# RWKV scan of a hybrid layer: four matrix levels as a TensorE loop, the values' products in front of it, one mask buffer per group

### What does this kernel compute?

```python
def step(S, inp):
    k_t, v_t, w_t, kk_t, a_t = inp[:5]
    s_kk = jnp.einsum("...vk,...k->...v", S, kk_t)
    S = S * w_t[..., None, :] - s_kk[..., :, None] * (kk_t * a_t)[..., None, :] + v_t[..., :, None] * k_t[..., None, :]
    if need_out:
        return S, jnp.einsum("...vk,...k->...v", S, inp[5])
    return S, None

S, out = lax.scan(step, S0, xs)      # 256 context tokens, then 512 latent tokens, 8 heads of 64 x 64 state
```

### What was edited?

TensorE's program for the levels 2, 4, 8 and 16 becomes one loop that runs four times (`pe.Fori(0, last)`), with a body that holds X for both lanes and Y for both lanes. As one program text serves all four rounds, the waits inside it cannot count up: four new semaphores for each lane (`mask_in`, `inverse_in`, `turned_in`, `product_in`) are waited for at 1 and then cleared by TensorE. The products of the values (`of_values`), which stood between X and Y of the first level, stand in front of the loop. `lm` has one buffer for each lane in place of five, and GpSimd makes the masked copy of a level once TensorE has read that of the level before. The last level stays outside the loop, with the counting semaphores. The arithmetic is the same.

```diff
--- before.py
+++ after.py
@@ -1005,7 +1005,7 @@
         qt, kt, ti, td, xd = (each(n, [P, PAIRS, C]) for n in ("qt", "kt", "ti", "td", "xd"))
         at, bt, vv, ro = (each(n, [P, PAIRS, C]) for n in ("at", "bt", "vv", "ro"))
         rr, uu, tm = (each(n, [P, PAIRS, C]) for n in ("rr", "uu", "tm"))
-        lm = each("lm", [P, len(LEVELS), PAIRS, C])
+        lm = each("lm", [P, PAIRS, C])
 
 
         run = each("st_run", [P, PAIRS, C])
@@ -1038,15 +1038,18 @@
             return [Turns(sem(f"rws_{name}{g}"), [names(u) for u in lanes[g]]) for g in range(2)]
 
 
-        pe_s = steps("pe", lambda u: ["Q", "K", "V", f"X{LEVELS[0]}", "M", f"Y{LEVELS[0]}"]
+        pe_s = steps("pe", lambda u: ["Q", "K", "V", "M", f"X{LEVELS[0]}", f"Y{LEVELS[0]}"]
                      + [x + str(s) for s in LEVELS[1:] for x in ("X", "Y")]
                      + (["A", "R", "U"] if u in lanes[1] else ["R", "A", "U"]) + (["B", "O"] if u.out else ["S"]))
         dve_s = steps("dve", lambda u: ["tt_m", "td", "ti"] + ["bt"] * u.out + ["mt"] + ["at"] * u.out
-                      + [x + str(s) for s in LEVELS[:-1] for x in ("ti", "td")] + ["td_half", "td_end"]
+                      + [f"ti{s}" for s in LEVELS[:-1]] + [f"td{LEVELS[-2]}", "td_half", "td_end"]
                       + ["share"] * bool(u.boundary) + ["s1", "s2"] * (not u.out) + ["share"] * (u.boundary == 0) + ["run", "fwd"] * (u.boundary is not None))
-        act_s = steps("act", lambda u: ["lt", "qt", "kt", "v"] + [f"x{s}" for s in LEVELS] + ["r", "u"] + ["out"] * u.out)
+        act_s = steps("act", lambda u: ["lt", "qt", "kt", "v"] + [f"x{LEVELS[-1]}"] + ["r", "u"] + ["out"] * u.out)
         prep_s = steps("prep", lambda u: ["p"] + ["rho"] * u.out + ["kf", "q", "k"])
-        level_s = steps("level", lambda u: [f"m{s}" for s in LEVELS])
+        level_s = steps("level", lambda u: [f"m{LEVELS[-1]}"])
+
+        mask_in, turned_in, inverse_in, product_in = (
+            [sem(f"rws_{name}{g}") for g in range(2)] for name in ("mask_in", "turned_in", "inverse_in", "product_in"))
         gi_s = steps("gi", lambda u: ["gi"])
         copy_s = steps("copy", lambda u: ["vs", "pd"] + ["ro"] * u.out)
         state_in = sem("rws_state")
@@ -1126,9 +1129,16 @@
             for i in range(n_turns):
                 for n in range(len(LEVELS)):
                     for g in at_work(i):
-                        act_s[g].wait(g_, i, "lt")
-                        level_s[g].mark(g_.tensor_tensor(lm[g][:, n], lt[g][:],
-                                                         mask(1 - lanes[g][i].z, M_OFF + n, [P, PAIRS, C]), ALU.mult))
+                        if n:
+                            pe_s[g].wait(g_, i, f"X{LEVELS[n - 1]}")
+                        else:
+                            act_s[g].wait(g_, i, "lt")
+                        off = g_.tensor_tensor(lm[g][:], lt[g][:], mask(1 - lanes[g][i].z, M_OFF + n, [P, PAIRS, C]),
+                                               ALU.mult)
+                        if n < last:
+                            off.then_inc(mask_in[g], 1)
+                        else:
+                            level_s[g].mark(off)
                 for g in at_work(i + 1):
                     prepare(i + 1, g)
 
@@ -1168,7 +1178,11 @@
                 for s in LEVELS:
                     for g in at_work(i):
                         pe_s[g].wait(act, i, f"X{s}")
-                        act_s[g].mark(act.activation(xd[g][:], bank(g, 1, 0), ACT.Copy))
+                        copied = act.activation(xd[g][:], bank(g, 1, 0), ACT.Copy)
+                        if s == LEVELS[-1]:
+                            act_s[g].mark(copied)
+                        else:
+                            copied.then_inc(product_in[g], 1)
                 for g in at_work(i + 1):
                     values(i + 1, g)
                 in_order = i >= first_slot
@@ -1262,7 +1276,7 @@
                 for m in range(PAIRS):
                     for h in range(2):
                         (p, c), (q, d) = half_of(h, z), half_of(h, 1 - z)
-                        mm = pe.matmul(psw[g][1][q, 0, m * C + c.start:m * C + c.stop], lm[g][p, last, m, d], ti[g][p, m, c],
+                        mm = pe.matmul(psw[g][1][q, 0, m * C + c.start:m * C + c.stop], lm[g][p, m, d], ti[g][p, m, c],
                                        start=True, stop=True)
                 return mm
 
@@ -1351,29 +1365,36 @@
                     pe.sem_inc(turn, 1)
                     pe_s[g].mark(each_turned(lambda pairs: bank(g, 0, 1)[:, 2 * pairs:2 * pairs + 2, :].rearrange("p m x -> p (m x)"), vs[g]))
 
-                def off_product(n, g):
-                    level_s[g].wait(pe, i, f"m{LEVELS[n]}")
-                    if n == 0:
-
-                        act_s[g].wait(pe, i, "kt")
-                    dve_s[g].wait(pe, i, f"ti{LEVELS[n - 1]}" if n else "at" if lanes[g][i].out else "mt")
+                for g in both:
+                    of_values(i, g)
+                for g in both:
+                    act_s[g].wait(pe, i, "kt")
+                    dve_s[g].wait(pe, i, "at" if lanes[g][i].out else "mt")
+                    pe.sem_inc(inverse_in[g], 1)
+                    pe.sem_inc(turned_in[g], 1)
+                with pe.Fori(0, last):
+                    for g in both:
+                        pe.wait_ge(mask_in[g], 1)
+                        pe.sem_clear(mask_in[g])
+                        pe.wait_ge(inverse_in[g], 1)
+                        pe.sem_clear(inverse_in[g])
+                        pe_s[g].mark(each_head(g, 1, 0, lm[g], ti[g]))
+                    for g in both:
+                        pe.wait_ge(product_in[g], 1)
+                        pe.sem_clear(product_in[g])
+                        pe.wait_ge(turned_in[g], 1)
+                        pe.sem_clear(turned_in[g])
+                        pe_s[g].mark(each_head(g, 1, 0, td[g], xd[g]))
+                for g in both:
+                    level_s[g].wait(pe, i, f"m{LEVELS[-1]}")
+                    dve_s[g].wait(pe, i, f"ti{LEVELS[-2]}")
                     pe.sem_inc(turn, 1)
-                    pe_s[g].mark(each_head(g, 1, 0, lm[g][:, n], ti[g]) if n < last else last_off(i, g))
-
-                def on_product(n, g):
-                    act_s[g].wait(pe, i, f"x{LEVELS[n]}")
-                    dve_s[g].wait(pe, i, f"td{LEVELS[n - 1]}" if n else "td")
+                    pe_s[g].mark(last_off(i, g))
+                for g in both:
+                    act_s[g].wait(pe, i, f"x{LEVELS[-1]}")
+                    dve_s[g].wait(pe, i, f"td{LEVELS[-2]}")
                     pe.sem_inc(turn, 1)
-                    pe_s[g].mark(each_head(g, 1, 0, td[g], xd[g]) if n < last else last_turned(i, g))
-
-                for n in range(last + 1):
-                    for g in both:
-                        off_product(n, g)
-                    if n == 0:
-                        for g in both:
-                            of_values(i, g)
-                    for g in both:
-                        on_product(n, g)
+                    pe_s[g].mark(last_turned(i, g))
                 if goes_ahead(i):
                     from_state(i, 0)
                     ahead_of_state(i, 0)
@@ -1441,8 +1462,14 @@
                         dve_s[g].mark(v.tensor_tensor(ti[g][:], ti[g][:], bank(g, 1, 0), ALU.subtract))
 
                         dve_s[g].wait(v, i, f"ti{s}")
-                        dve_s[g].mark(v.transpose(td[g][:].rearrange("p m x -> p (m x)"),
-                                                  ti[g][:].rearrange("p m x -> p (m x)")))
+                        if s != LEVELS[-2]:
+                            v.sem_inc(inverse_in[g], 1)
+                        turned = v.transpose(td[g][:].rearrange("p m x -> p (m x)"),
+                                             ti[g][:].rearrange("p m x -> p (m x)"))
+                        if s != LEVELS[-2]:
+                            turned.then_inc(turned_in[g], 1)
+                        else:
+                            dve_s[g].mark(turned)
                 for g in both:
                     pe_s[g].wait(v, i, f"Y{LEVELS[-1]}")
                     for h in range(2):
```

### What did one profiled run look like?

One profiled execution on the slowest core, in us unless ns is written; L12 is line 12 of the kernel. 1 busy time (PEld: TensorE's weight loads), 2 busy tenths in 40 slices (PEclk: granted clock), 3 DMA queues, 4 the chain that ended last, 5 costly groups with the idle time before them and its releaser, 6 DMA issues. The chain is left out here.

```text
span 978.5 us, 16524 instructions; the slowest of 8 cores (959.9 to 978.5 us)
## 1 busy us (share of the span) xinstructions
PE 698.7 (71%) x6710; PEld 422.0 (43%) x6710; DVE 513.6 (52%) x1060; ACT 259.5 (27%) x598; POOL 343.0 (35%) x365
## 2 busy tenths in 40 slices
PE   5869877495999965778787878766691276565665
PEld 2257666263454433666666757653341021111111
DVE  1395767714824678555455654523518843343343
ACT  0544232111312666233222222213310101001111
POOL 0123554300020027554235423411003477777640
PEclk9879897797998977787677667766885599999898
DMA  8963566425111522200000000004924799999991
GB/s 242 323 175 110 182 190 199 158 92 187 60 60 51 194 83 80 94 3 2 3 3 2 2 3 3 2 1 166 315 101 132 270 326 328 328 329 330 319 340 68
DMA packets 38314, 143.27 MB, mean 146 GB/s; under 512 B 6424, under 2 KB 7960, under 8 KB 35296
## 3 DMA queue, kind: packets, MB, share of 16 engines
q1 hardware_dynamic: 19808, 75.11, 23.6%
q0 software_dynamic: 18432, 67.12, 20.5%
HBM read 141.95 MB, written 0.26 MB: 145 GB/s over the span
## 5 line engine op out<-in xcount | busy, mean ns | idle before, releaser
L2706 PE MATMUL ps_y<-v_rows,weighted_token_of 128*64 128x512 f32 x256 | 127.7, 634 | 102.4 <-ACT weighted_token_of L2694 46.4
L2661 DVE SCALAR_TENSOR_TENSOR u_rows<-u_rows,h_rows 128x1024 f32<-128x1024 f32 x64 | 78.0, 1229 | 101.4 <-DMA u_rows<-in_u,slot_expert 59.4
L2706 PEld LDWEIGHTS ps_y<-v_rows,weighted_token_of 128*64 128x64 f32 x256 | 32.6, 143 | 197.0 <-issue 144.9
L1130 POOL TENSOR_TENSOR lm<-lt,rwkv_masks 128x256 f32<-128x256 f32 x85 | 58.9, 726 | 143.3 <-ACT lt L1159 143.1
L2652 POOL DMA_INDIRECT u_rows<-in_u,slot_expert x64 | 69.0, 1077 | 95.9 <-DVE slot_expert L2594 69.2
L2652 POOL DMA_INDIRECT v_rows<-in_v,slot_expert x64 | 70.6, 1103 | 38.4 <-PE ps_y L2706 20.1
L632 DVE SCALAR_TENSOR_TENSOR vM<-vM,silu_x 128x1024 f32<-128x1024 f32 x32 | 54.5, 1721 | 30.6 <-DMA vM<-in_ada_rows 30.5
L1207 PE MATMUL ps_rs<-xd,td 64*64 64x64 f32 x1088 | 49.7, 235 | 19.7 <-issue 16.1
L1171 ACT ACTIVATE xd<-ps_rs 128x256 f32<-128x256 f32 x85 | 32.7, 384 | 101.8 <-PE ps_rs L1207 74.8
L300 POOL TENSOR_TENSOR win_lo<-win_ring,win_hi 128x1024 fp32r<-128x1024 f32 x9 | 23.6, 2623 | 101.9 <-ACT win_hi L343 101.9
L1441 DVE TENSOR_TENSOR ti<-ti,ps_rs 128x256 f32<-128x256 f32 x68 | 27.8, 409 | 58.2 <-PE ps_rs L1207 58.0
(11 more groups left out here) (478 smaller groups left out, 1473.8 us busy)
## 6 DMA issues: line engine op xcount, KB each, us to landing
vM<-in_ada_rows SPq DMA_DIRECT2D x32, 512.0 KB, 4.5
wide<-in_w_wide SPq DMA_DIRECT2D x8, 2048.0 KB, 12.7
gate_w<-in_w_wide SPq DMA_DIRECT2D x10, 1024.0 KB, 6.5
win_ring<-in_w_rw SPq DMA_DIRECT2D x14, 512.0 KB, 5.8
fX<-in_ada_w SPq DMA_DIRECT2D x2, 2048.0 KB
x_slots<-in_x_slots SPq DMA_DIRECT2D x1, 2048.0 KB, 17.1
h_f<-in_ada_w SPq DMA_DIRECT2D x1, 2048.0 KB
ada_row<-in_ada_rows SPq DMA_DIRECT2D x4, 512.0 KB
```

The source lines that it names most:

```text
L1130: level_s[g].mark(g_.tensor_tensor(lm[g][:, n], lt[g][:], mask(1 - lanes[g][i].z, M_OFF + n, [P, PAIRS, C]), ALU.mult))
L2661: v.scalar_tensor_tensor(out=u[:, s % RU], in0=u[:, s % RU], scalar=1.0, in1=b.h2_rows[:], op0=ALU.mult, op1=ALU.mult, accum_out=dots[:, s ...
L2706: mm = pe.matmul(ps_y[k][0:TO, :], lhs[:, s // GROUP % 2, s % GROUP], vv[:, s % RV, k * (D // 2):(k + 1) * (D // 2)], start=(s == 0), stop ...
```

### How fast was the old version?

| what | value |
|---|---|
| median of 3 runs | 983.1 us (981.01, 983.1, 1013.43) |
| the profiled execution | 980.34 us; span of its slowest core 978.5 us |
| granted TensorE clock, mean of the slowest core | 0.825 of full speed |
| TensorE matmul busy | 698.7 us (71%) |
| VectorE busy | 513.6 us (52%) |
| ScalarE busy | 259.5 us (27%) |
| GpSimd busy | 343.0 us (35%) |
| the scan's levels and state products on that core | about 397 us to 667 us of the span |

### What happened to the run time?

The edit saved 2.5% of the run time.

The changed kernel takes 960.47 us (median of 4 runs, 958.34 to 962.89). Against the kernel before, the ratio is 0.9746 with a 95% interval of 0.9699 to 0.9793, which is 25 us of 983.1; the two medians themselves lie 22.6 us apart. All ratios leave out the executions, of any kernel, in which the cores of one die ran some per cent longer at a lower clock. The prediction had named 984 us, and a chance of 0.08 for a gain over 2%.

What follows compares the result with a forecast made beforehand. It took the scan, about 270 us, as bound by a 2.5 us dependence ring per level plus 36.3 us of TensorE stops for code. Terms -17 + 6 + 10 gave about no change, 982 us; it predicted 984 us, between 967 and 1024.

Steps and rivals of the forecast that it cites:

- 13 packets less: In the scan, three of four copies of each level removed: 3,264 TensorE instructions, about 13 code packets.
- Code not fetched gives back 15 to 20 us: In the scan, fewer TensorE stops waiting for code, 1.6 us a stop: 15 to 20 us back, 17 in the sum.
- Clears and loop as a loss of 10 us: In the levels' ring of dependences, clears, count and branch add 0.2 to 0.35 us a round, 7 to 12 us over 36.
- Values in front, 6 us: Ahead of the first X, the values' products no longer fill a gap: 0.7 us a turn, 6 us lost.
- One mask buffer costs nothing: In the levels, a mask copy of 0.73 us a lane fits into 2.5 us: no cost.
- The way to slower, code fetched again at each branch back: At the loop's 27 returns, code refetched at 1.6 us each: 43 us more, near 1015 us; slower by over 2%: 0.32.

### Why was the prediction wrong, and what the change does?

The prediction of 984 us was a sum: about 17 us back from code that need not be fetched, 6 us lost by the values' products standing in front, 10 us lost by clears and loop. The measured change is a gain of 25 us (ratio 0.9746). Stops below are TensorE's idle times of 1 us or more without a releaser; they, the periods and the eight turns are means over the eight cores of one traced execution of each kernel.

**The main cause.** TensorE had stood still for 36 us of the scan, in some 18 stops of about 2 us, because its next packet of code was asked for too late. The further semaphore instructions that the loop needs in front of the products make that request come earlier, whether there is a loop or not. The number that shows it: the kernel before with eight clears of unused semaphores a level, and nothing else changed, took 967.72 us where the kernel before took 988.85 beside it, ratio 0.9772 (0.9726 to 0.9818). Its stops were down from 36.0 to 10.4 us and its code no shorter (55 packets against 54). The stops went away where the clears stand, in the four regular levels (15.2 us to nothing), and in the last level right behind them (9.6 us to nothing); elsewhere they stayed (11.2 and 10.4 us). The changed kernel with its loop written out shows the same: 0.9829 and 55 packets, with 0.2 us of stops in the levels and 10.8 us elsewhere. Borders of packets that had only moved would not do that: 19 packets a core start while the levels run in the kernel before, 22 with the eight clears and 20 in the loop written out. Without the clears, the same order of work with one mask buffer took 1000.44 us (988.85 beside it) with 37.3 us of stops. Why the request comes earlier is not shown. Increments in the place of the clears took away the stops in the four levels as well, which speaks against the clear as such. One semaphore instruction in front of each product had been there all along, a wait with an increment in it, and had not been enough.

**"13 packets less": right, 54 to 41.** The step that failed is the next one.

**"Code not fetched gives back 15 to 20 us": mis-sized, and put down to the wrong thing.** It took each packet to carry its share of the stops. In the changed kernel the stops go from 36.0 to 2.1 us, 34 us, although 41 packets are still moved. 25 us of the 34 come without any code saved (36.0 to 11.0 us with the loop written out), all of them in the levels. 9 us come with the loop (11.0 to 2.1), nearly all of them outside the levels (10.8 to 1.7); how the loop does that is not shown. The stops were a matter of when a packet is asked for, which a table of waits cannot tell. The time of a packet beside the time of a stop can: one packet started at 438.70 us, TensorE ran dry at 438.91 and went on at 441.15, and 18 of the 37 packets of the scan looked like this.

**Clears and loop as a loss of 10 us: the size nearly right, the sign of their effect wrong.** The estimate was 0.2 to 0.35 us a round. A level without a stop took 2.50 us before; the two middle periods of a turn now take 2.88 us on average, 0.38 us more, about 12 us over the 32 rounds of eight turns. Of the 0.38 us about 0.28 come with the clears written out and 0.1 with the loop. What the sum lacked is that the clears give back 25 us of stops. The loop is worth having too: from written out to looped, eight turns go from 217.8 to 208.8 us. In the ratio the step is from 0.9829 to 0.9746, two figures measured apart, whose intervals touch at 0.979.

**Values in front, 6 us: mis-sized.** Alone, moving them cost 1.46%, 14 us. The estimate counted only the products themselves. What it lacked is a new wait, for ScalarE's copy of the values: 8.0 us in 9 turns on the slowest core. The stops in the eight turns are also 4 us longer, and the half clock lasts 11 us longer.

**One mask buffer costs nothing: right.** The ratio is 1.0125 with it and 1.0146 without, the values in front in both.

**The way to slower, code fetched again at each branch back: did not occur.** A loop of two rounds whose body, with 274 instructions, is longer than a packet moved 46 packets, as counted without a refetch. The Trainium skill, "Runtime: NRT & Kernel Launch", section "Instruction fetch mechanics", has a stall when a taken branch leaves the two pages of code at hand. By that rule a body that reaches over one border need not stall, and the trace agrees with its 46 packets. The same section of the Trainium skill calls the crossing of a 16 KiB border mostly hidden; here the measurement decides otherwise, with 36 us of stops in 270.

**What the sum left out: the clock.** Eight turns take 24.9 us less. TensorE's idle time in them falls from 51.0 to 36.7 us: the stops in them lose 30 us, and all other waiting grows by 16 us. The other 10.5 us are time in which TensorE multiplies, 182.6 us before and 172.1 after, for the same work but for one product of about 1 us at the edge of the stretch. That goes with the clock. The half clock (1.2 GHz) lasted 112 us of the eight turns before and 61 us after, and products outside the levels are slower by it (two 128x128 multiplies take 0.69 us at the half and 0.44 us at the full clock). The more the stops, the longer the half clock, in the main: 60 to 88 us with 11 us of stops or less, 86 and 98 us in the two kernels with 20.4 and 13.7 us, 112 to 134 us with 36 us or more. No run holds the clock apart from the stops, so that they cause it is argued, not shown.

### What carries over to other kernels?

An idle TensorE whose wait names no releaser, again and again in the middle of a product and for about 2 us each time, may be waiting for code. Look at when the packets of the instruction queue leave. If they leave as the stops begin, the length of the code is only half the matter: a spare semaphore instruction in the stretch that stops may give back more than a shorter program. Here one clear for each level of 128 instructions took 13 of the 15 us of stops in the levels, and 1.7% of the time, with no other change. Where nothing was added, the stops stayed. A spare instruction has its price as well: with eight a level the period grew by over 0.5 us, and with increments little of the gain was left. A change that brings several things at once is best run with each alone: here one part cost 1.5%, one did nothing, and the one that had been taken for overhead carried the gain.

### What did the runs show of the hardware?

- In all kernels the number of q8 packets is TensorE's recorded instructions (multiplies, weight loads and sequencer instructions, loops counted once) over 256, rounded down: 13,962 in the kernel before give 54.5, and 54 packets moved. TensorE resumed some 2.3 to 2.8 us after the packet's start in the kernel before (438.70 to 441.15 us, for one).
- Clears and increments of semaphores have a side effect on the supply of code, in the stretch in which they stand. Stops in the four levels were 15.2 us, with 8 clears a level 0, with 8 increments 0, with one clear 2.0 us; elsewhere they stayed between 10 and 15 us. The Trainium skill, "Advanced Engine Details and Errata", section "Sequencer Loop", has control instructions handled in the sequencer's microcode and engine instructions pushed into a queue; that the microcode sees to the next packet on such an occasion is a guess that none of the runs shows.
- Taken branches back cost about 0.1 us a round (middle periods of 2.78 and 2.88 us on average), and brought no packet of their own, also with a body of more than one packet.
